# Rows of peer_v gathered once per core by a list made on the chip, with eight rows of w_ada moved between the gathers

## What was changed

The experts' numbers of the 8192 picks are turned into one list of distinct experts per core: one-hot vectors of each pick's two key numbers (ScalarE) are multiplied on TensorE into a 128 x 128 table of how often each expert was picked, a running sum over it gives each distinct expert a rank, the ranks are looked up for all picks, and each rank is mapped to a column and a partition of a 64-column list. Columns past the end of the list hold an index out of bounds, for which no row is fetched. The 64 gathers of peer_v then take this list, after the 64 gathers of peer_u and no longer between them. The 64 x 8192 weights are spread by TensorE into one matrix per gather (w_slot) instead of the diagonals. There are still 64 gathers, with 64 times the same matmuls behind them. The last eight rows of w_ada for g2 are loaded between the gathers of the two tables, by GpSimd, in gather buffers, of which there are 12 instead of 15; the first eight come after w_q instead of before it.

```diff
-         + pair_loads("out0", "out2") + pair_loads("out1", "out3") + ada_loads("g2", 0, 8) + pair_loads("wq0", "wq2")
-         + pair_loads("wq1", "wq3") + ada_loads("g2", 8))
+         + pair_loads("out0", "out2") + pair_loads("out1", "out3") + pair_loads("wq0", "wq2") + pair_loads("wq1", "wq3")
+         + ada_loads("g2", 0, G2_FIRST))
...
-GATHERS = []
-for _j in range(PICKS):
-    GATHERS.append(("u", _j))
-    while sum(table == "v" for table, _ in GATHERS) < _j + 1 - u_lead(_j):
-        GATHERS.append(("v", sum(table == "v" for table, _ in GATHERS)))
-G_SLOTS = 15
+GATHERS = [("u", j) for j in range(PICKS)] + [("g2", k) for k in range(G2_FIRST, KD)] + [("v", c) for c in range(CHUNKS)]
+G_SLOTS = 12
+AT_RANK, AT_LOOK, AT_PLACE, AT_HOT, AT_INDEX = 24, 26, 34, 36, 44
...
+                elif table == "g2":
+                    pool.dma_start(gathered[s][:, :], ada_d[G2, j]).then_inc(gathered_in[s], 16)
+                else:
+                    if j == 0:
+                        pool.wait_ge(index_made, 1)
+                    pool.indirect_dma_start(gathered[s][:, :], None, pv_d[:, :],
+                                            bass.IndirectOffsetOnAxis(ap=index[:, j:j + 1], axis=0),
+                                            bounds_check=last_expert, oob_is_err=False).then_inc(gathered_in[s], 16)
...
+            def one_hot(dst, minus, first, n, sem_made):
+                for t in range(n):
+                    order.mark(act.activation(dst[:, t, :], iota[:, :], ACT.Abs, bias=minus[:, first + t:first + t + 1]))
+                order.settle()
+                order.link(act.activation(dst[:, :, :], dst[:, :, :], ACT.Relu, scale=-1.0, bias=1.0))
+                act.sem_inc(sem_made, 1)
...
+            for j in range(PICKS):
+                take_dot(j)
+                if j == AT_RANK:
+                    rank_experts()
+                if 0 <= j - AT_LOOK < OWN // LOOK // 2:
+                    look_up(2 * (j - AT_LOOK))
+                    look_up(2 * (j - AT_LOOK) + 1)
+                if j == AT_PLACE:
+                    place()
+                if 0 <= j - AT_HOT < OWN // GROUP:
+                    hot_experts(j - AT_HOT)
+                if j == AT_INDEX:
+                    list_experts()
...
+            pe.wait_ge(wgt_split, 1)
+            finish(pe.matmul(claim("wt")[:, 0:OWN], split[:, 2, :], pair[:, :], start=True, stop=True))
+            for g in range(OWN // GROUP):
+                out = claim(f"w{g}")
+                pe.wait_ge(hot_w_made, g + 1)
+                for i in range(GROUP):
+                    t = g * GROUP + i
+                    mm = pe.matmul(out[:, i * CHUNKS:(i + 1) * CHUNKS], hot[t // BATCH][:, t % BATCH, :], hot_w[g % 2][:, i, :],
+                                   start=True, stop=True)
+                finish(mm)
+                add_late_ada(G2_FIRST + g)
...
-            for j in range(PICKS):
+            for j in range(CHUNKS):
...
                 for c in (0, 2, 1, 3):
-                    mm = pe.matmul(outs[c], diag[:, j % DIAGS, :], gathered[s][:, c * CH:(c + 1) * CH],
-                                   start=j == 0, stop=j == PICKS - 1)
+                    mm = pe.matmul(outs[c], w_slot[:, j, :], gathered[s][:, c * CH:(c + 1) * CH],
+                                   start=j == 0, stop=j == CHUNKS - 1)
```

More of the change, by code:

```diff
@@ L71 @@
 EARLY = 4
+G2_FIRST = 8
 def g1_pieces(i):
@@ L123 @@
 BANK = {name: n % 7 for n, name in enumerate(JOBS)}
-BANK |= {"g2r0": 0, "g2r1": 1, "y0": 5, "y1": 6, "fold_z2": 0}
+GROUP, LOOK = 8, 4
+BANK |= {"ids": 0, "m": 5, "base": 6, "slots": 6, "wt": 2, "g2r0": 0, "g2r1": 1, "y0": 5, "y1": 6, "fold_z2": 0}
+BANK |= {f"ht{i}": 1 + i % 4 for i in range(OWN // LOOK)}
+BANK |= {f"look{i}": i % 5 for i in range(OWN // LOOK)}
+BANK |= {f"w{i}": (3 + i) % 5 for i in range(OWN // GROUP)}
 ADA_BANK = 7
-JOBS += ["g2r0", "g2r1", "y0", "y1", "fold_z2"]
+JOBS += (["ids"] + [f"ht{i}" for i in range(OWN // LOOK)] + ["m", "base"] + [f"look{i}" for i in range(OWN // LOOK)]
+         + ["slots", "wt"] + [f"w{i}" for i in range(OWN // GROUP)] + ["g2r0", "g2r1", "y0", "y1", "fold_z2"])
 JOB = {name: n for n, name in enumerate(JOBS)}
@@ L132 @@
 PICKS = PH // 2 * TOPK
-LEAD = 6
-def u_lead(j):
-    return max(1, LEAD - max(0, j - PICKS // 4) // 4)
-GATHERS = []
-for _j in range(PICKS):
-    GATHERS.append(("u", _j))
-    while sum(table == "v" for table, _ in GATHERS) < _j + 1 - u_lead(_j):
-        GATHERS.append(("v", sum(table == "v" for table, _ in GATHERS)))
-GATHERS += [("v", _j) for _j in range(sum(table == "v" for table, _ in GATHERS), PICKS)]
-GATHER = {name: n for n, name in enumerate(GATHERS)}
-G_SLOTS = 15
-DIAGS = 8
+CHUNKS = PICKS
+BATCH = 16
+GATHERS = [("u", j) for j in range(PICKS)] + [("g2", k) for k in range(G2_FIRST, KD)] + [("v", c) for c in range(CHUNKS)]
+GATHER = {name: n for n, name in enumerate(GATHERS)}
+G_SLOTS = 12
+AT_RANK, AT_LOOK, AT_PLACE, AT_HOT, AT_INDEX = 24, 26, 34, 36, 44
+LOOK_ORDER = list(range(12, 16)) + list(range(12))
+ROW_CHUNK = 8
+ROUND = float(2 ** 23)
 class Order:
@@ L251, in build_layer, with small @@
         dots, acts, wgt = scratch("dots", [P, PICKS]), scratch("acts", [P, PICKS]), scratch("wgt", [P, PICKS])
-        diag = scratch("diag", [P, DIAGS, OWN])
-        assert pick_at[0] <= GT + 16 * KB
+        chosen, junk = at("chosen", [P, NK], GT), at("junk", [P, LOOK, NK], hot_at)
+        assert pick_at[0] <= GT + 8 * KB, pick_at[0] - GT
+        hot = [at(f"hot{i}", [P, BATCH, NK], a) for i, a in enumerate((PR, GT + 8 * KB, slot_at[HOT_SLOTS[0]], slot_at[HOT_SLOTS[1]]))]
+        hot_t = [hot[2], hot[3]] + [at(f"hot_t{i}", [P, BATCH, NK], UT + (16 + 8 * i) * KB) for i in range(2)]
+        hot_e = [at(f"hot_e{i}", [P, GROUP, NK], UT + (16 + 4 * i) * KB) for i in range(4)]
+        w_slot = at("w_slot", [P, CHUNKS, OWN], UT + 16 * KB)
+        hot2 = [at(f"hot2_{i}", [P, GROUP, NK], V + (16 + 4 * i) * KB) for i in range(2)]
+        hot_w = [at(f"hot_w{i}", [P, GROUP, CHUNKS], V + (20 + 2 * i) * KB) for i in range(2)]
+        dedupe_at = [V + 36 * KB]
+        def small(name, shape, dt=F32):
+            t = at(name, shape, dedupe_at[0], dt)
+            n = 4
+            for m in shape[1:]:
+                n *= m
+            dedupe_at[0] += (n + 31) // 32 * 32
+            return t
+        split = small("split", [P, 3, P])
+        minus_id = small("minus_id", [P, 2, OWN])
+        rank, e_t = small("rank", [P, NK]), small("e_t", [P, OWN])
+        rank_t, minus_p, c_t, w_t = (small(n, [P, OWN]) for n in ("rank_t", "minus_p", "c_t", "w_t"))
+        base_rank = small("base_rank", [P, 1])
+        assert dedupe_at[0] <= V + 40 * KB
+        bits = at("bits", [P, 6, OWN], cand_at, U32)
+        index_f, index = at("index_f", [P, 3, CHUNKS], cand_at), at("index", [P, CHUNKS], hot_at, U32)
         p_w = at("p_w", [P, NT, 2, HT], PR)
@@ L303, in build_layer @@
         assert const_at[0] <= nc.sbuf_usable_end, (const_at[0], nc.sbuf_usable_end)
-        gather_at = [slot_at[SLOT[n]] for n in sorted(LAST_USE)] + [UT + 16 * KB]
+        gather_after = sorted(LAST_USE[n] for n in range(SLOTS) if n not in HOT_SLOTS)
+        gather_at = [slot_at[SLOT[n]] for n in gather_after]
         assert len(gather_at) == G_SLOTS
@@ L317, in build_layer @@
         x_in = [sem(f"x_in{n}") for n in range(NT)]
-        halo_in, x_own_in, x1_scaled = (sem(n) for n in ("halo_in", "x_own_in", "x1_scaled"))
+        halo_in, x_own_in = sem("halo_in"), sem("x_own_in")
         small_in, b_gate_in = sem("small_in"), sem("b_gate_in")
@@ L334, in build_layer @@
             "norm_asked", "xn_made", "halo_made", "xt_kept", "halo_kept"))
-        row_made = {v: sem(f"row_made_{v}") for v in ADA}
+        row_made = sem("row_made")
         row_kept = {v: sem(f"row_kept_{v}") for v in ADA[2:]}
@@ L351, in build_layer @@
         sc_kept = sem("sc_kept")
-        gexp_asked, gexp_made, picked, gate_made = (sem(n) for n in ("gexp_asked", "gexp_made", "picked", "gate_made"))
-        pair_made = sem("pair_made")
+        gexp_asked, gexp_made, picked = (sem(n) for n in ("gexp_asked", "gexp_made", "picked"))
         gathered_in = [sem(f"gathered_in{i}") for i in range(G_SLOTS)]
-        gather_free = [sem(f"gather_free{i}") for i in range(G_SLOTS)]
-        dotted, diag_made = sem("dotted"), sem("diag_made")
+        summed, late_added = sem("summed"), sem("late_added")
+        dotted = sem("dotted")
+        split_made, hot1_made, hot2_made, m_added = (sem(n) for n in ("split_made", "hot1_made", "hot2_made", "m_added"))
+        hot_t_kept, counted, rank_made, looked, slot_made = (sem(n) for n in (
+            "hot_t_kept", "counted", "rank_made", "looked", "slot_made"))
+        hot_p_made, hot_e_made, hot_e_used, index_made = (sem(n) for n in (
+            "hot_p_made", "hot_e_made", "hot_e_used", "index_made"))
+        acted, wgt_split, hot_w_made, w_kept = (sem(n) for n in ("acted", "wgt_split", "hot_w_made", "w_kept"))
```

(205 more changed lines are left out.)

92 lines of the change are left out of this document (44 added, 48 removed).

## What the kernel has to compute

```python
def _peer(u, wq, subkeys, pu, pv):            # T = 512, D = 2048, 16384 experts
    qh = (ut @ wq).reshape(T, PEER_HEADS, 2, PEER_KEY_DIM // 2)
    scores = jnp.einsum('thpd,hpnd->thpn', qh, subkeys)
    top_s, top_i = lax.top_k(scores, PEER_TOPK)          # 8 heads, top 16
    cand = top_s[:, :, 0, :, None] + top_s[:, :, 1, None, :]
    best_s, best_c = lax.top_k(cand.reshape(...), PEER_TOPK)
    expert = i1 * N_KEYS + i2
    gate = softmax(best_s)
    act = gelu(einsum('pd,phkd->phk', xb, pu[eb]))       # rows of peer_u
    return einsum('phk,phkd->pd', gate * act, pv[eb])    # rows of peer_v
...
mod = silu(c) @ w_ada + b_ada      # sh1, sc1, g1, sh2, sc2, g2
u = LN(x) * (1 + sc2) + sh2
x = LN_2(alpha * x + g2 * _peer(u, ...))
```

## Baseline

| | us |
|---|---|
| median of 3 runs | 994.62 |
| lowest, highest | 992.82, 996.86 |
| profiled execution, its own time | 1004.5 |
| its span (slowest of 8 cores, 998.6 to 1002.6) | 1002.6 |
| TensorE busy | 667.5 (67%) |
| VectorE busy | 270.4 (27%) |
| ScalarE busy | 143.0 (14%) |
| GpSimd busy | 183.0 (18%) |
| DMA moved | 327.10 MB, mean 326 GB/s |

### Its profile

The page is one execution under the profiler, slowest core; times in us unless marked ns, Lnnn a source line. Parts: engine busy times, 40 slices in busy tenths (PEclk is TensorE's granted clock), DMA queues, the critical chain, the costliest instruction groups (busy, mean ns, idle before and its releaser), DMA issues.

```text
span 1002.6 us, 8758 instructions; the slowest of 8 cores (998.6 to 1002.6 us)
## 1 busy us (share of the span) xinstructions
PE 667.5 (67%) x2856; PEld 243.3 (24%) x2856; DVE 270.4 (27%) x422; ACT 143.0 (14%) x324; POOL 183.0 (18%) x157
## 2 busy tenths in 40 slices
PE   0665677999889989997877535556454555565453
PEld 0311034566255532232223101111111111111111
DVE  4100003103131010002312685333323333333334
ACT  0620043101011010020022111111111111111110
POOL 4000000000000000000000325734434343434200
PEclk9977569599888868887869855765677765655675
DMA  9999999999999999999999999999999999999991
GB/s 261 336 335 340 339 341 317 341 340 339 329 333 334 339 340 322 341 336 337 332 340 338 331 336 336 334 332 339 340 318 341 342 335 331 331 344 333 325 342 50
DMA packets 46437, 327.10 MB, mean 326 GB/s; under 512 B 5977, under 2 KB 5977, under 8 KB 6771
## 3 DMA queue, kind: packets, MB, share of 16 engines
q1 hardware_dynamic: 26157, 189.56, 56.5%
q0 software_dynamic: 18560, 134.23, 39.7%
q10 hardware_dynamic: 1676, 2.75, 0.9%
HBM read 325.99 MB, written 0.52 MB: 326 GB/s over the span
## 4 chain that ended last, share of the span: by engine, by line
DMA 63%; PE 28%; DVE 3%; issue 2%; SPq 2%; ACT 1%; POOL 1%; DVEq 0%; ACTq 0%; POOLq 0%
DMA gathered<-peer_v,expert 25%; DMA slot<-w_ada 17%; DMA gathered<-peer_u,expert 11%; DMA slot<-w_in 7%; PE ps L1024 5%; PE ps L957 5%; PE ps L1003 4%; PE ps L1166 4%; DMA slot<-w_q 3%; PE ps L1245 2%; PE ps L1118 2%; PE ps L1006 2%; SPq L401 2%; PE ps L977 1%; PE ps L1055 1%
## 5 line engine op out<-in xcount | busy, mean ns | idle before, releaser
L1245 PE MATMUL ps<-gathered,diag 128*64 128x512 f32 x512 | 204.7, 944 | 170.5 <-DMA gathered<-peer_v,expert 170.5
L456 POOL DMA_INDIRECT gathered<-peer_u,expert x64 | 89.4, 1397 | 675.5 <-DVEq L877 540.6
L885 DVE SCALAR_TENSOR_TENSOR gathered<-gathered,u_twice 128x2048 f32<-128x2048 f32 x64 | 146.7, 2292 | 236.2 <-DMA gathered<-peer_u,expert 233.0
L957 PE MATMUL ps<-slot,cond_pad 128*32 128x512 f32 x768 | 135.8, 816 | 103.8 <-DMA slot<-w_ada 103.8
L1245 PEld LDWEIGHTS ps<-gathered,diag 128*64 128x64 f32 x512 | 50.6, 193 | 324.4 <-issue 324.3
L456 POOL DMA_INDIRECT gathered<-peer_v,expert x64 | 83.0, 1297 | 80.5 <-PE ps L1245 40.7
L957 PEld LDWEIGHTS ps<-slot,cond_pad 128*32 128x32 f32 x768 | 22.1, 124 | 187.4 <-issue 186.6
L593 ACT ACTIVATE acts<-dots 128x1 f32<-128x1 f32 x64 | 13.0, 203 | 312.8 <-DVEq L888 312.6
L627 DVE TENSOR_TENSOR mods<-ps,mods 128x512 f32<-128x512 f32 x6 | 4.2, 692 | 129.7 <-PE ps L957 129.7
L1003 PE MATMUL ps<-slot,u_own 128*64 128x512 f32 x128 | 38.6, 734 | 0.3 <-DMA slot<-w_in 0.3
L1166 PE MATMUL ps<-p_n,xn 128*128 128x256 f32 x128 | 37.2, 456 | 1.8 <-DVEq L756 1.8
(11 more groups left out here) (225 smaller groups left out, 434.6 us busy)
## 6 DMA issues: line engine op xcount, KB each, us to landing
slot<-w_ada SPq DMA_DIRECT2D x96, 1024.0 KB, 22.5
slot<-w_in SPq DMA_DIRECT2D x44, 1024.0 KB, 21.5
slot<-w_out SPq DMA_DIRECT2D x16, 1024.0 KB, 21.9
slot<-w_q SPq DMA_DIRECT2D x16, 1024.0 KB, 28.6
xn<-x_nat SPq DMA_DIRECT2D x4, 1024.0 KB, 12.3
slot<-w_kt SPq DMA_DIRECT2D x4, 1024.0 KB, 18.8
sk_t<-subkeys ACTq DMA_DIRECT2D x1, 1024.0 KB, 11.7
gathered<-peer_u,expert POOLq DMA_INDIRECT x64, 42.4
```

The lines of the kernel that those rows point to most:

```text
L456: pool.indirect_dma_start(gathered[s][:, :], None, (pu_d if table == "u" else pv_d)[:, :], bass.IndirectOffsetOnAxis(ap=expert[:, j:j + 1] ...
L885: order.link(dve.scalar_tensor_tensor(gathered[s][:, :], gathered[s][:, :], 1.0, u2_twice[:, :], ALU.mult, ALU.mult, accum_out=dots[:, j:j ...
L957: mm = pe.matmul(ps[32 * c:32 * c + 32, ADA_BANK, :], cond_pad[:, k, :], w[:, c, :], start=k == 0, stop=k == KD - 1)
L1245: mm = pe.matmul(outs[c], diag[:, j % DIAGS, :], gathered[s][:, c * CH:(c + 1) * CH], start=j == 0, stop=j == PICKS - 1)
```

## On the chip

The kernel now needs 2.5% less time.

| | before | after |
|---|---|---|
| median, us | 994.88 (4 runs) | 968.35 (4 runs) |
| lowest, highest | 992.82, 996.86 | 967.11, 975.18 |
| ratio to before (of the mean times), 95% interval | | 0.9748, 0.9698 to 0.9797 |
| profiled execution, its own time; span | 1004.5; 1002.6 | 968.43; 966.9 |
| DMA moved | 327.10 MB | 306.41 MB |

The changed kernel is 26.5 us faster; 948 us was predicted. The two profiles are 35.7 us apart, as the profiled execution of before was a long one.

A forecast was written before the change was run, and what follows sets the result against it. The prediction took DMA to bound the kernel, with TensorE slightly slower in the peer_v stage. Last dot 775 + spreading 38 + peer_v 125 + tail 15 gave a 953 us span, 945 as a median; it predicted 948 us, range 925 to 985.

The forecast's parts named there:

- DMA bounds the kernel, and fewer bytes shorten it: Whole kernel: DMA is full in every slice, 329 GB/s in the gather stage, while TensorE and VectorE wait; the change removes bytes.
- Distinct rows: 5200, a gather of 2.0 us: peer_v gathers: of a core's 8192 picks a guessed 5200 are distinct, about 80 rows in a gather, 2.0 us.
- Last dot near 775 us: End of the peer_u stage: DMA needs 230 us from near 537, VectorE 200 us from 565; last dot near 775.
- barely balanced: peer_u stage: VectorE, with 64 dots and some 50 us of list-making, barely keeps up; 12 buffers absorb its bunching.
- About 38 us between the last dot and the first peer_v matmul: Between the tables: the weight matrices are spread between eight adds of w_ada, about 38 us in which DMA half idles.
- eight adds of 1.94: Between the tables, within the 38 us: eight adds of w_ada of 1.94 us each, at half clock.
- TensorE sets the peer_v stage, 64 x 1.95 = 125 us: peer_v stage: TensorE, busy without pause, takes about 1.95 us for each of 64 chunks, 125 us, slightly more than DMA.
- the 0.8 to 0.9 that was foreseen: peer_v stage: TensorE's clock was 0.8 to 0.9 where nearly always busy, and here it will be busy without pause.
- The slow side: peer_v stage: clock stays low, 3.5 us a chunk instead of 1.95, about 1045 us; chance of slower by over 0.5%: 0.11.
- The sum: Whole span: 775 + 38 + 125 + 15 = 953 us against 1002.6, or 945 us as a median.
- the tail: End of the kernel, behind the peer_v stage: 15 us, as before the change.

## Review

### Why the prediction was right in direction and range, and too hopeful in size

The main cause of the 26.5 us: each row of peer_v is fetched once per core, 5656 rows in place of 8192, 20.8 MB less in a kernel that DMA bounds. With the list kept but every gather filled up to 128 rows again, the kernel took 1016.8 us, against 968.35 with the rows left out and 994.9 before. So the bytes save 48.4 us, and the new order with its list-making costs 22 us.

**DMA bounds the kernel, and fewer bytes shorten it.** Right. Before, the DMA share was 0.98 from 650 us to the end of the gathers at 985 us, at 330 GB/s.

**Distinct rows: 5200, a gather of 2.0 us.** The guess was too low. 5656 rows are fetched, 88 per gather; 88.4 x 8 KB at 336 GB/s, what a full DMA moved in this stage once the seam was shortened, is 2.15 us, an estimate.

**Last dot near 775 us.** It ended at 780.5. The gathers began at 540.3 instead of 537, VectorE took its first dot at 576 instead of 565, and its 64 dots with the list took 204 us. The 12 buffers did not absorb its bunching: VectorE stood 16.8 us for the table of counts, which ScalarE's one-hot vectors feed, its look-ups came right behind, and the DMA share was 0.85 from 660 to 690 us and 0.78 from 690 to 735. With the list made seven dots later the kernel took 959.9 us, and DMA became the next limit of the dots ahead of the list: VectorE then waited 11.0 us for gathers. The prediction had named the stage as barely balanced, but had no term for idle DMA in it.

**About 38 us between the last dot and the first peer_v matmul.** This term was the most mis-sized: the stretch, the seam between the two tables, took 48.2 us. Of these 4.3 stand ahead of the first of eight rounds of 5.47 us. Of a round, 3.68 us are the 16 records that spread a group's weights and 1.94 us the late rows of w_ada, slightly overlapped, all at a granted clock of 0.50. The foreseen 38 us, less eight adds of 1.94, left 22.5 us for all the rest; it took some 33. DMA was to half idle in the 38 us; its share was 0.75, which is 12 us idle, and 4.3 us more came behind, up to 862 us. With seven eighths of the spreading left out the seam took 21.1 us and the kernel 954.7 us; so about 14 us of the 27 cut from it are on the path, and most of the rest turns into waits for gathers. The eight late rows of w_ada, loaded between the tables and added in the seam, are worth their place: with them ahead of the gathers, and the list late in both, the kernel took 970.9 us instead of 959.9, for the last dot ended 27 us later and DMA stood idle in the seam (share 0.20).

**TensorE sets the peer_v stage, 64 x 1.95 = 125 us.** The sum was right (122.6 us), but by luck: its reason held only for the first half, and there the chunks were shorter than foreseen, behind it longer. On the backlog of buffers the clock came up to 1.00, above the 0.8 to 0.9 that was foreseen, and a chunk took about 1.7 us; from about 890 us on the chain goes through DMA, whose 2.15 us per gather is the slower. The slow side, a clock that stays low at 3.5 us a chunk, did not happen: the granted clock was 0.50 from 829 to 831 us, 0.84 from 831 to 833 and 1.00 behind that. The Trainium skill, page "TensorE: Matmul & The Clock Gate", Part 1, says that the default is the throttled state and that activity releases it. The trace agrees in this stage; in the seam ahead of it, where TensorE was busy 44.7 of 48 us at 0.50, it does not, and there the measurement decides.

**The sum.** In the spans it came out 14 us short: the last dot 5.5, the seam 10, the peer_v stage 2.4 the other way, the tail 0.5. The median is 20 us above the forecast; the remaining 6 us come from the step from span to median: the sum gave 945 us as a median, 8 below its span, since the profile of before was a long one, and the forecast was set at 948, 5 below the span, without a reason for the 3 us; the measured median is 1.5 us above the span (968.35 against 966.9).

### What to carry to other kernels

Where DMA bounds a kernel, fetching a repeated row once pays by its bytes, but count first how often rows really repeat. The list, and the barrier it puts between the two tables, then decide how much is left: here 22 of 48 us went to them. Look for the stretches where every buffer is full and nobody frees one, keep the list's steps off the engine that frees the buffers until their inputs are there, and put transfers that don't need the list into the gap.

### What the runs showed of the hardware that was not expected

- **A busy TensorE at the low clock.** In the seam (781 to 829 us, between the last dot and the first peer_v matmul) TensorE was busy 44.7 of 48 us at a granted clock of 0.50, the lower of its two levels (1.2 GHz), on 64-column matmuls with a 128x128 weight load each and on 32-row outputs of 512 columns. With unused 512-column matmuls ahead of it the clock was 1.00 there (735 to 774 us), fell behind two waits of 3.61 and 2.27 us, and was 0.50 in the seam all the same (783 to 822 us, busy 39.0 of 39.0 us). On the peer_v matmuls right behind the seam (64-row outputs of 512 columns) it was 0.50 from 829 to 831 us and 1.00 behind 833 us. In the run with seven of eight 64-column matmuls left out it rose within the seam, and the eight records on a late row took 1.07 us instead of 1.94. What sets these cases apart was not tried further.
- **Rows out of bounds still cost a packet.** The 2536 spare places showed as packets under 512 B. The packets were 46443 with them and 46444 with every row fetched; only the bytes fell.
- **GpSimd's issue of a gather slows beside the dots.** The fastest take 0.94 us; in the run of back-to-back dots (744 to 757 us) each takes 1.91 us, and with 0.30 us between them that is exactly VectorE's 2.21 us per dot:

```profile
746.28 1.91 POOL L493 DMA_INDIRECT gathered<-peer_u,expert  x1 [0.30 <-issue]
747.29 2.29 DVE L959 SCALAR_TENSOR_TENSOR gathered<-gathered,u_twice 128x2048 f32<-128x2048 f32 x1
748.49 1.91 POOL L493 DMA_INDIRECT gathered<-peer_u,expert  x1 [0.30 <-issue]
```

  The Trainium skill, page "GPSIMD Engine Reference", section Specifications, says that GpSimd shares its SBUF interfaces with VectorE and contends with instructions that have two SBUF inputs, as these dots have. The trace fits that: issues that fall among the look-ups, VectorE instructions with one input in PSUM and one in SBUF, take 0.94 us (671 to 692 us). No run here takes the dots' second input away to prove it.
